# Where the low half of a streamed weight panel is made: GpSimd alone, or ScalarE, a DMA and GpSimd

### What is the reference?

```python
for layer in range(DEPTH):                       # second block
    y = _rms_norm(h, mix_norm_g[layer])
    ...                                          # chunk gating, or dilated attention
    h = h + y
    y = _rms_norm(h, mlp_norm_g[layer])
    h = h + jnp.square(jax.nn.relu(y @ w_up[layer])) @ w_down[layer]
return _rms_norm(h, final_norm_g)
```

### Which lines change?

For each panel, ScalarE now writes two things: the rounded copy `WH` as before, and then the negative of the panel, rounded to fp32r, for columns 1024 to 2047, into that half of `WL`. GpSimd issues an accumulating DMA that adds `RAW` to those columns in place, and behind the issue computes the first 1024 columns of `WL` itself in two operations of 512 columns. Each half of each slot has a semaphore of its own that counts 16 per panel; TensorE and SyncE wait on these. The loops of GpSimd over panels are unrolled. A few semaphores of the mixer stage are merged into others, with the counts moved accordingly.

```diff
-PARTS = 4
+PARTS = 2
...
         @block.gpsimd
-            def low_part(s, part):
-                cs = slice(part * PANEL // PARTS, (part + 1) * PANEL // PARTS)
-                gp.tensor_tensor(WL[:, s, cs], RAW[:, s, cs], WH[:, s, cs].bitcast(f32), ALU.subtract).then_inc(lo_ready, 1)
...
-                    gp.wait_ge(hi_ready, i * 2 + (3 + s))
-                    gp.wait_ge(panel_used, i * 2 + (1 + s))
-                    low(s)
+            def low(m):
+                s, far = m % 2, half_of(1)
+                if m == 0:
+                    gp.wait_ge(S["quarter_hi_ready"], 2)
                 else:
+                    gp.wait_ge(hi_ready, m + 1)
+                    gp.wait_ge(minus_ready, m + 1)
+                    gp.dma_start(WL[:, s, far].bitcast(f32), RAW[:, s, far], accum_op=ALU.add).then_inc(lo_ready[s][1], 16)
+                for part in range(2):
+                    cs = slice(part * PANEL // 4, (part + 1) * PANEL // 4)
+                    gp.tensor_tensor(WL[:, s, cs], RAW[:, s, cs], WH[:, s, cs].bitcast(f32), ALU.subtract)\
+                      .then_inc(lo_ready[s][0], 8)
+                if m == 0:
+                    gp.wait_ge(minus_ready, 1)
+                    gp.dma_start(WL[:, s, far].bitcast(f32), RAW[:, s, far], accum_op=ALU.add).then_inc(lo_ready[s][1], 16)
...
         @block.sync
-                sp.wait_ge(lo_ready, PARTS * (m - 1))
+                for done in lo_ready[m % 2]:
+                    sp.wait_ge(done, 16 * (m // 2))
                 load(m, m % 2)
...
         @block.tensor
                 part = c * PARTS // PANEL + 1
-                if part > waited[0]:
-                    waited[0] = part
-                    pe.wait_ge(lo_ready, n * PARTS + part)
+                while part > waited[0]:
+                    pe.wait_ge(landed[waited[0]], value)
+                    waited[0] += 1
...
         @block.scalar
+            def minus_high(slot):
+                cs = half_of(1)
+                nc.scalar.activation(WL[:, slot, cs], RAW[:, slot, cs], ACT.Copy, scale=-1.0).then_inc(minus_ready, 1)
...
                 hi(WH[:, slot, :], RAW[:, slot, :]).then_inc(hi_ready, 1)
+                minus_high(slot)
```

More of the change, by code:

```diff
@@ L330, in program, with half_of @@
         raw_loaded = (S["raw_even_loaded"], S["raw_odd_loaded"])
-        hi_ready, lo_ready, panel_used = S["panel_hi_ready"], S["panel_lo_ready"], S["panel_used"]
+        hi_ready, minus_ready, panel_used = S["panel_hi_ready"], S["minus_high_ready"], S["panel_used"]
+        lo_ready = [[S[f"low_{slot}_{part}"] for part in range(PARTS)] for slot in range(2)]
+        def half_of(part):
+            return slice(part * PANEL // PARTS, (part + 1) * PANEL // PARTS)
         block = ctx.enter_context(nc.Block())
@@ L369, in load_both @@
                     m = sp.snap(i * 2 + (2 + s))
-                    sp.wait_ge(lo_ready, i * (2 * PARTS) + PARTS * (1 + s))
+                    for done in lo_ready[s]:
+                        sp.wait_ge(done, i * 16 + 16)
                     sp.dma_start(RAW[:, s, :], panels[bass.ds(m, 1)].rearrange("a p c -> (a p) c"))\
@@ L389, in _ @@
                 load_both(i)
-            sp.wait_ge(lo_ready, PARTS * (NPANEL - 2))
+            for done in lo_ready[(NPANEL - 1) % 2]:
+                sp.wait_ge(done, 16 * ((NPANEL - 1) // 2))
             load(NPANEL - 1, (NPANEL - 1) % 2)
@@ L403, in _ @@
         def _(gp):
-            def low_part(s, part):
-                cs = slice(part * PANEL // PARTS, (part + 1) * PANEL // PARTS)
-                gp.tensor_tensor(WL[:, s, cs], RAW[:, s, cs], WH[:, s, cs].bitcast(f32), ALU.subtract).then_inc(lo_ready, 1)
[L408 to L414, removed]
-                else:
[L416 to L422, removed]
-                    gp.wait_ge(hi_ready, i * 2 + (3 + s))
-                    gp.wait_ge(panel_used, i * 2 + (1 + s))
-                    low(s)
-            with gp.Fori(0, N_MLA // 2 + 1) as i:
-                both_slots(i)
+            def low(m):
+                s, far = m % 2, half_of(1)
+                if m == 0:
+                    gp.wait_ge(S["quarter_hi_ready"], 2)
+                else:
+                    gp.wait_ge(hi_ready, m + 1)
[8 more added lines that the diff above has]
+                    gp.dma_start(WL[:, s, far].bitcast(f32), RAW[:, s, far], accum_op=ALU.add).then_inc(lo_ready[s][1], 16)
+            for m in range(N_MLA + 4):
+                low(m)
             gp.wait_ge(S["latent_split"], KQ + KC)
@@ L435, in _ @@
             gp.drain()
[L436 to L440, removed]
+            for m in range(N_MLA + 4, NPANEL):
+                low(m)
             gp.wait_ge(S["norm_hi"], KD * len(SPLIT) + KD + 2)
@@ L458, in panel @@
             def panel(n, slot):
-                return WH[:, slot, :], WL[:, slot, :], n, [0]
+                return WH[:, slot, :], WL[:, slot, :], n * 8 + (16 - 8 * slot), [0], lo_ready[slot], n
             def low_up_to(w, c):
-                n, waited = w[2], w[3]
+                value, waited, landed = w[2:5]
                 part = c * PARTS // PANEL + 1
-                if part > waited[0]:
-                    waited[0] = part
-                    pe.wait_ge(lo_ready, n * PARTS + part)
+                while part > waited[0]:
+                    pe.wait_ge(landed[waited[0]], value)
+                    waited[0] += 1
             def signal(end, sig, last):
@@ L482, in tile_of @@
                 wh, wl = w[:2]
-                pe.wait_ge(hi_ready, w[2] + 1)
+                pe.wait_ge(hi_ready, w[5] + 1)
                 columns = [slice(at + j * width + f * 128, at + j * width + f * 128 + 128) for j in range(k1 - k0)]
@@ L900, in row_sums @@
                     nc.tensor.matmul(bank(4 + j)[:, :], ONES[:, :], WT[:, 4 * j:4 * j + 4, :].rearrange("p g t -> p (g t)"),
-                                     start=True, stop=True).then_inc(S["rowsum_made"], 1)
+                                     start=True, stop=True).then_inc(S["mixed"], 1)
             def mixed(g):
                 if g == 0:
-                    pe.wait_ge(S["wt_split"], 1)
-                    pe.wait_ge(S["mix_split"], NT)
+                    pe.wait_ge(S["mix_split"], NT + 1)
                 o = bank(4 + g % 4)
@@ L932, in _ @@
                     if j == 0:
-                        pe.wait_ge(S["mix_split"], NT + g + 1)
+                        pe.wait_ge(S["mix_split"], NT + g + 2)
                     for f in range(2):
@@ L1281, in split_quarter @@
                     end.then_inc(S[sig], 1)
+                if part == 3:
+                    minus_high(slot)
             def split_at(m):
@@ L1745, in _ @@
                 nc.scalar.activation(SQ[:, :, :].rearrange("p a n -> p (a n)"), NV[:, tt, :], ACT.Square,
-                                     accum_out=ST[:, 4, tt:tt + 1]).then_inc(S["nv_var"], 1)
+                                     accum_out=ST[:, 4, tt:tt + 1]).then_inc(S["mix_gelu"], 1)
             split_at(N_MIX + 6)
-            act.wait_ge(S["nv_var"], NT)
+            act.wait_ge(S["mix_gelu"], 8 + NT)
             nc.scalar.activation(ST[:, 5, :], ST[:, 4, :], ACT.Sqrt, bias=EPSC[:, 0:1], scale=1.0 / 1024)\
-                .then_inc(S["nv_var"], 1)
+                .then_inc(S["mix_gelu"], 1)
             for tt in range(NT):
@@ L1754, in _ @@
             act.wait_ge(S["mix_prepared"], 1)
-            hi(WTH[:, :, :], WT[:, :, :]).then_inc(S["wt_hi"], 1)
+            hi(WTH[:, :, :], WT[:, :, :]).then_inc(S["mix_hi"], 1)
             for f in range(KD):
@@ L2450, in _ @@
             half_gate(0)
-            ve.wait_ge(S["nv_var"], NT + 1)
+            ve.wait_ge(S["mix_gelu"], 8 + NT + 1)
             v.reciprocal(inv, root)
@@ L2459, in _ @@
             half_gate(1)
-            ve.wait_ge(S["wt_hi"], 1)
-            lo(WTL[:, :, :], WT[:, :, :], WTH[:, :, :]).then_inc(S["wt_split"], 1)
+            ve.wait_ge(S["mix_hi"], NT + 1)
+            lo(WTL[:, :, :], WT[:, :, :], WTH[:, :, :]).then_inc(S["mix_split"], 1)
             half_gate(2)
             for j in range(2):
-                ve.wait_ge(S["rowsum_made"], j + 1)
+                ve.wait_ge(S["mixed"], j + 1)
                 for g in range(4 * j, 4 * j + 4):
@@ L2473, in low_mixed @@
             def low_mixed(g):
-                ve.wait_ge(S["mix_hi"], NT + g + 1)
+                ve.wait_ge(S["mix_hi"], NT + g + 2)
                 gs = slice(128 * g, 128 * g + 128)
@@ L2481, in _ @@
                     ve.drain()
-                    ve.wait_ge(S["mixed"], g + 1)
+                    ve.wait_ge(S["mixed"], g + 3)
                     ve.wait_ge(S["mix_u_gelu"], g + 1)
```

### What does the profiler show before the change?

How to read it: one execution, slowest core, us unless ns; L and a number is a source line. 1 busy time by engine, 2 the same in 40 slices (tenths; PEclk the granted TensorE clock), 3 DMA queues, 4 the chain that set the end, 5 groups by cost and what they waited for, 6 DMA issues and landing times.

```text
span 2133.8 us, 31557 instructions
## 1 busy us (share of the span) xinstructions
PE 2114.8 (99%) x11014; PEld 1794.3 (84%) x11014; DVE 1469.4 (69%) x2016; ACT 914.6 (43%) x1319; POOL 1003.7 (47%) x707
## 2 busy tenths in 40 slices
PE   9999999999999999999999999999999999999998
PEld 7888888777888888887788889988888888899887
DVE  7746556786777777778275787777655556877775
ACT  4423333554655555455445423333354445422333
POOL 4444544455433333435435655555433424655553
PEclk9999999999999999999999999999999999999998
DMA  6232222233222222232312223324222121223231
GB/s 225 87 108 78 87 81 98 90 109 109 85 88 84 79 79 79 79 129 79 119 65 106 90 97 104 112 98 138 79 80 80 60 80 60 99 99 106 100 105 62
DMA packets 38583, 202.18 MB, mean 95 GB/s; under 512 B 4427, under 2 KB 9675, under 8 KB 16236
## 3 DMA queue, kind: packets, MB, share of 16 engines
q1 hardware_dynamic: 34016, 193.56, 26.7%
q10 hardware_dynamic: 4492, 7.60, 1.1%
HBM read 195.90 MB, written 5.24 MB: 94 GB/s over the span
## 4 chain that ended last, share of the span: by engine, by line
PE 88%; DVE 5%; issue 2%; ACT 1%; DVEq 1%; DMA 1%; POOL 1%; SPq 0%; POOLq 0%; ACTq 0%
PE bank L488 14%; PE bank L489 13%; PE bank L494 13%; PE bank L475 10%; PE bank L476 10%; PE bank L477 10%; PE bank L1001 3%; PE bank L995 3%; PE bank L996 3%; PE bank L982 2%; PE bank L987 1%; DVE X L2210 1%; PE bank L1092 1%; DVE T L2207 1%; PE bank L785 1%
## 5 line engine op out<-in xcount | busy, mean ns | idle before, releaser
L406 POOL TENSOR_TENSOR WL<-RAW,WH 128x512 fp32r<-128x512 f32 x700 | 997.4, 1456 | 1102.5 <-ACT WH L1257 1102.5
L1257 ACT ACTIVATE WH<-RAW 128x2048 fp32r<-128x2048 f32 (+1 forms) x190 | 336.5, 1773 | 238.2 <-PE bank L494 121.8
L488 PE MATMUL bank<-HB,WH 128*128 128x512 f32 x776 | 308.1, 397 | 0.8 <-DVEq L2679 0.8
L489 PE MATMUL bank<-HB,WH 128*128 128x512 f32 x776 | 302.6, 390 | 0.0
L494 PE MATMUL bank<-HB,WL 128*128 128x512 f32 x776 | 194.0, 392 | 0.0
L488 PEld LDWEIGHTS bank<-HB,WH 128*128 128x128 f32 x776 | 145.8, 188 | 32.9 <-issue 1.4
L494 PEld LDWEIGHTS bank<-HB,WL 128*128 128x128 f32 x776 | 145.6, 188 | 32.4 <-issue 2.4
L489 PEld LDWEIGHTS bank<-HB,WH 128*128 128x128 f32 x776 | 145.8, 188 | 30.2 <-issue 1.0
L1257 ACT ACTIVATE HIDH<-T 128x512 fp32r<-128x512 f32 x64 | 40.0, 625 | 172.1 <-DVE T L2607 170.8
L1257 ACT ACTIVATE EH<-SUMS 128x1536 fp32r<-128x1536 f32 x24 | 35.7, 1489 | 175.7 <-DVEq L2567 175.7
L475 PE MATMUL bank<-HIDH,WH 128*128 128x512 f32 x256 | 99.7, 390 | 0.0
(11 more groups left out here) (495 smaller groups left out, 5237.3 us busy)
## 6 DMA issues: line engine op xcount, KB each, us to landing
RAW<-panels SPq DMA_DIRECT2D x174, 1024.0 KB, 4.8
xsave<-X ACTq DMA_DIRECT2D x4, 512.0 KB, 2.8
X<-xsave ACTq DMA_DIRECT2D x1, 2048.0 KB, 11.8
TAB<-scratch SPq DMA_DIRECT2D x16, 128.0 KB, 5.4
out<-ACC SPq DMA_DIRECT2D x8, 256.0 KB, 2.3
X<-xin SPq DMA_DIRECT2D x3, 512.0 KB, 9.0
T<-xtok SPq DMA_DIRECT2D x2, 512.0 KB, 11.8
U<-xtok SPq DMA_DIRECT2D x2, 512.0 KB, 13.6
```

Of the source, the lines that this page charges most:

```text
L406: gp.tensor_tensor(WL[:, s, cs], RAW[:, s, cs], WH[:, s, cs].bitcast(f32), ALU.subtract).then_inc(lo_ready, 1)
L488: nc.tensor.matmul(o, wh[:, columns[k - k0]], xh[:, k, :], start=first and k == k0, stop=False)
L489: nc.tensor.matmul(o, wh[:, columns[k - k0]], xl[:, k, :], start=False, stop=False)
L1257: return nc.scalar.activation(dst, src, ACT.Copy)
```

### What were the times without the change?

| | before |
|---|---|
| timed runs, median | 2135.28 us |
| profiled execution: span in the trace | 2133.8 us |
| TensorE busy | 2114.8 us (99%) |
| VectorE busy | 1469.4 us (69%) |
| GpSimd busy | 1003.7 us (47%) |
| ScalarE busy | 914.6 us (43%) |
| TensorE's granted clock, all slices but the last | 90% of full speed or more |
| HBM traffic | 94 GB/s over the span |

### What was expected?

TensorE was taken to bound the kernel, with most panels hiding the low half's new latency. Losses of 1 to 3 us at a few places, less some given back, made about +5 us: 2140 us, within 2131 to 2168.

### Did it help?

Change in run time: +1.9%.

The changed kernel takes 2176.09 us (2175.53 and 2176.64) against 2135.28 us: 1.019 times as long, 95% interval 1.016 to 1.0219. It is 40.8 us slower, 1.9%; as the interval reaches past 2%, it is not settled on which side of 2% the loss lies.

The account below looks back on a forecast made before the run.

Parts of the forecast that it names:

- TensorE bounds the kernel: TensorE is busy 2114.8 of 2133.8 us, so at most 19 us of gaps, start and end included, could be won.
- The durations of the new path: Low half behind the high copy: near half 4.9 us, far half 6 to 8 us, its transfer 4 to 6 us.
- Most panels hide the new latency: Panels split 11.2 us apart, one ahead of TensorE, leave some 9 us behind the copy; few places lose 1 to 3.
- The copy's 165 us: ScalarE's negated copy of 1024 columns adds about 0.95 us per panel, 165 us in all, on an engine 43% busy.
- a few where ScalarE comes late: Places where ScalarE is late lose 1 to 3 us each, inside about +5 us for everything.
- Some is given back where VectorE no longer meets GpSimd: With two of four GpSimd operations per panel removed, VectorE meets GpSimd less; an unsized gain inside about +5 us.
- The strongest rival of the forecast: Transfer of 12 us or more, or issue holding GpSimd up: 175 us of TensorE stalls, 2310 us; slower by over 2%: 0.13.

### Why was the prediction wrong?

Forecast were 2140 us and at most 2168; measured were 2176. The main cause of the 40.8 us is that the change put two delays into chains of ScalarE and VectorE which TensorE waits for at some twenty places. Of 33.6 us by which intervals between matmuls grew, 23.7 end with one of these two engines and 10.0 with a late low half; another 8.9 us are matmuls that ran at half the clock behind the longest of these intervals. The first delay is ScalarE's negated copy, which stands in front of ScalarE's next work. The second is GpSimd's two operations behind the DMA issue, which VectorE has to wait out as a pair. The runs show both:

- With one wait more between GpSimd's two operations, which makes nothing earlier, the kernel took 2161.7 us, 14.4 less. About 4 of these lie at a place that a transfer had held up.
- With the accumulating DMA taken out and the copy kept, so that GpSimd makes the whole low half again, it took 2159.64 us, 24.1 above the kernel before; about 5 of these are low halves that TensorE waited for.
- Without the copy (the columns 1024 to 2047 of `WL` then hold other numbers) it took 2157.64 us, 18.4 less than the change; about 5 of these are low halves that came sooner.
- Without the copy and with the issue behind GpSimd's two operations, the longer intervals that end with VectorE or ScalarE were down from 23.7 to 1.8 us. The kernel still took 2154.23 us, 18.8 above the kernel before, as the half that the DMA completes then came late: 16.1 us of longer intervals end with it.

The steps of the forecast, one by one:

- *"TensorE bounds the kernel", with at most 19 us to win: right.* No variant came below the kernel before.
- *The durations of the new path: right.* The near half (columns 0 to 1023, made by GpSimd) was forecast 4.9 us behind the high copy and was there after 4.9 in the panel that was read; the far half (made by the DMA) was forecast after 6 to 8 us and was there after 6.1. The transfer takes 4.6 us at the median, inside the 4 to 6 estimated.
- *"Most panels hide the new latency": right.* Over 175 panels, nine places got a longer interval that ended with a low half, 10 us together. But at a place that VectorE ended, the low half can have come just before: in front of the longest interval's end (3.35 us) the near half was ready 0.8 us before the matmul, and with the wait between GpSimd's operations that interval was still 3.10 us, now ended by the near half.
- *The copy's 165 us "on an engine busy for 43%": the size was right (182 us measured), the reading of it failed.* A share of busy time was taken for room. The copy stands in order in front of the next work of ScalarE, 0.95 us each time, and at dependent places that next work is what VectorE and then TensorE wait for. The sum had "a few where ScalarE comes late", inside about 5 us for everything; without the copy the kernel was 18.4 us faster, some 13 of them apart from the low halves.
- *"Some is given back where VectorE no longer meets GpSimd": this term had the wrong sign.* The sum of overlaps did fall: VectorE's operation that makes the low half of the hidden activations (`HIDL`) went from 1.29 to 0.69 us at the median. But VectorE had met one operation of GpSimd at a time, which cost it at most 1.1 us (0.7 to 1.8). Behind the issue it meets both, and pays up to 2.6 us (0.7 to 3.3). What counts on a path is the longest block where someone waits, and not the total. With one wait between the two operations, VectorE's longest `HIDL` operation fell from 3.3 to 2.0 us and the kernel by 14.4 us, so the term was worth some 10 to 14 us against.
- *TensorE's clock was not in the sum at all.* In the kernel before no two matmuls start over 1.4 us apart. After the change there are eight intervals of 2.2 to 3.35 us, and at six of them the granted clock falls from 2.4 GHz to half, 1.2 GHz. A matmul of 512 columns then follows the last after 0.43 us where it was 0.23: 8.9 us over the run, over a fifth of the loss, on top of the stalls themselves. The windows of the changed kernel before and behind the end of the longest interval, at 1842.33 (busy us and count by engine, granted clock, DMA share, GB/s):

```profile
1840.50:1843.20 2.70, 0.87 (x4) 0.77 (x5) 2.70 (x3) 2.01 (x4) 1.02 (x1) 1.00 0.65 121
1843.20:1846.60 3.40, 3.40 (x10) 2.63 (x9) 1.46 (x3) 3.21 (x4) 0.00 (x0) 0.50 0.81 258
```

The strongest rival of the forecast, a transfer of 12 us or more, or an issue that holds GpSimd up, so that every panel stalls TensorE, did not come. One transfer of 175 took over 11 us (11.4, near the kernel's start), and GpSimd's next operation starts 0.6 us into the issue.

What stays open is the exact split. The savings of the runs can't be added up, since a place can be held up by the copy, by GpSimd's pair and by a late half at once, and one late chain can hide another. The copy taken out together with the wait between GpSimd's operations, the issue staying in front, was not run. Among the orders that were run, none is as fast as GpSimd alone.

### What carries over to other kernels?

Work added to an engine that is half idle is free only where nobody waits for what stands behind it in that engine's order; look for the places where the critical engine waits for this one, and price the new operation there, once for each place. Where two engines hold each other up, look at the longest block on a path and not at the total overlap: fewer operations handed over back to back can hurt more than many that the other can get between. The engine that ended a wait is only the one that came last: taking it away can uncover another just behind it. And a stall of TensorE can cost a second time, in matmuls at half the clock behind it, as at six of the eight intervals of 2.2 to 3.35 us here.

### What did the runs show of the hardware that was not expected?

- GpSimd's two operations behind a DMA issue overlap in the trace, whose times for GpSimd are rough. The first starts 0.6 us into an issue of 0.88 us, each takes 1.59 us by the record but they follow each other every 1.25, and a VectorE operation with two inputs in SBUF gets in only when both are done (3.3 us instead of 0.7). Without an issue in front they follow each other every 1.25 us too but take 1.3, nose to tail, and VectorE gets in after one (1.8 us at most). A wait between the two brings VectorE's longest `HIDL` operation to 2.04 us. Why the issue changes the hand-over is not shown.
- The Trainium skill, "SBUF — State Buffer", section "Summary: rules for kernel authors", says that when a VectorE instruction has two SBUF inputs while a GpSimd instruction reads SBUF, the second to issue blocks until the first is finished. The kernel before agrees, with 1.8 us at most; the changed kernel shows that behind an issue it can be two instructions.
- A drain on GpSimd behind its DMA issue lasts until the transfer lands: with a drain behind each issue, GpSimd's next operation came 0.2 to 0.5 us behind the landing in all 174 cases, 4.74 us at the median behind the start of the issue, and the kernel took 2351.6 us.
- The accumulating transfer of 512 KB from SBUF to SBUF takes 4.6 us at the median from the start of its issue, hardly less than the 1 MB load from HBM (4.9 us). Its longest took 11.4 us in the changed kernel, 13.7 with the issue behind GpSimd's two operations and 15.3 with the copy left out as well, each 60 to 63 us after the kernel's start, among its loads.
